# Layer-norm statistics from pairs of chunks, gate matmuls in pairs, and 4 KB state rows, in a two-layer hybrid decoder step

### What does this kernel compute?

```python
def layer_norm(x, g, b):
    mu = jnp.mean(xf, axis=-1, keepdims=True)
    var = jnp.mean(jnp.square(xf - mu), axis=-1, keepdims=True)
    return (xf - mu) * lax.rsqrt(var + LN_EPS) * g + b
...
def gla_mixer(x, s0, w_in, w_gate_up, b_gate, norm_g, w_o):
    q, k, v, r, gl = split(x @ w_in)
    g = jax.nn.log_sigmoid(gl @ w_gate_up + b_gate) / GLA_TAU
    o, s = gla_core(q * dk ** -0.5, k, v, g, s0)      # S_t = diag(exp(g_t)) S_{t-1} + k_t^T v_t;  o_t = q_t S_t
    o = o * lax.rsqrt(jnp.mean(jnp.square(o), axis=-1, keepdims=True) + RMS_EPS) * norm_g
    return (o * jax.nn.silu(r)) @ w_o, s
...
for i in range(2):                                   # layer 0: GLA, layer 1: gated short convolution
    h = gla_mixer(x) if i == 0 else conv_mixer(x)    # conv: (bg * conv3(cg * h)) @ w_out
    x = layer_norm(ALPHA * x + h, ln1_g[i], ln1_b[i])
    x = layer_norm(ALPHA * x + jnp.square(jax.nn.relu(x @ w_up[i])) @ w_down[i], ln2_g[i], ln2_b[i])
```

### What was edited?

- Statistics: GpSimd adds two chunks of z (without the bias) into one bf16 chunk in the lower half of the tile's xb, and two f32 squares, which ScalarE now writes in the upper half of xb, into one bf16 chunk. The mean takes four matmuls in a row at the tile's last chunk, the variance four, one per pair; both come three steps after the chunk instead of two.
- Bias: the mean of the bias is computed once at the start with a small f32 matmul; the bias less its mean is the scalar of VectorE's subtraction, and the mean of the bias is added as ScalarE squares the mean.
- Normalisation starts a step later, and for the first three norms its 8 chunks spread over 10 steps.
- Gates: the gate weights and the low-rank input are held twice, on partitions 0 to 15 and 32 to 47, and two heads' gate matmuls are issued one after the other, on different rows, in two of the sixteen steps instead of four.
- States are stored partition-major in DRAM, so a row of a transfer is 4 KB instead of 1 KB.

```diff
-LIN_END = len(LIN) + 18
+LIN_END = len(LIN) + 19
+
+
+def lag_of(ln, c):
+
+    return 5 + (c if ln == 3 else 5 * c // 4)
...
-    sg = din("sg", (NSEQ, 4, 128, 256))
+    sg = din("sg", (NSEQ, 128, 4, 256))
...
+    zsqf = [[at("zsqf%d_%d" % (t, i), (128, 512), F32, XB + 8192 * t + 4096 + 2048 * i) for i in range(2)] for t in range(4)]
+    onesf = at("onesf", (128, 128), F32, XF + 45056 + 512)
+    absum = at("absum", (128, 3), F32, XF + 45056 + 1024)
...
-    wg = at("wg", (16, 512), F32, LNR)
+
+    wg = at("wg", (48, 512), F32, LNR)
...
-    glw = at("glw", (128, NCH, 16), BF16, LNR + 3072)
+    glw1 = at("glw1", (128, NCH, 16), BF16, LNR + 3072)
+    glw = at("glw", (128, NCH, 48), BF16, LNR + 6144)
...
+    abc = lambda ln, c: prx[:, 52 + 8 * ln + c:53 + 8 * ln + c]
+    mab = lambda ln: prx[:, 76 + ln:77 + ln]
...
-        pe.wait_ge(*s_glw.got())
+        pe.wait_ge(*s_glw2.got())
+        pe.wait_ge(*s_abs.got(2))
+        pe.matmul(pb[7][:, 0:3], lhsT=onesf[:], rhs=absum[:], start=True, stop=True).then_inc(*s_mabp.tick())
+        held[7] = s_abc.got()
...
-                if k < 4:
+                if k in (0, 2):
                     if k == 0:
                         pe.wait_ge(*s_glT.got(u))
-                    b = rot % 3
-                    rot += 1
-                    claim(b)
-                    pe.matmul(pb[b][:, :], lhsT=wg[:, k * 128:(k + 1) * 128], rhs=glT[:, :], start=True,
-                              stop=True).then_inc(*s_gtp.tick(u, k))
-                    held[b] = s_e1.got(u, k)
+                    claim(rot % 3)
+                    claim((rot + 1) % 3)
+                    for h in (k, k + 1):
+                        b = rot % 3
+                        rot += 1
+                        q = 32 * (h % 2)
+                        pe.matmul(pb[b][:, :], lhsT=wg[q:q + 16, h * 128:(h + 1) * 128], rhs=glT[q:q + 16, :], start=True,
+                                  stop=True).then_inc(*s_gtp.tick(u, h))
+                        held[b] = s_e1.got(u, h)
...
-        kln = 0
         for i in range(LIN_END):
             if i < len(LIN):
                 name, t, m = LIN[i]
@@ -551,40 +571,40 @@
             for ln, t in LN_TILES:
                 name = LN_NAME[ln]
                 if t == SMP:
-                    if POS[name, t, 0] + 2 != i:
+                    if POS[name, t, 0] + 3 != i:
                         continue
-                    bm = 6 + kln % 2
-                    claim(bm)
                     claim(5)
                     pe.wait_ge(*s_zb.got(ln, t, 0))
                     pe.wait_ge(*s_zsq.got(ln, t, 0))
                     z2 = zsq[0][:, :].rearrange("p (c n) -> p c n", c=NCH)
                     for c in range(NCH):
-                        pe.matmul(pb[bm][:, 0:NS], lhsT=ones_ln[:], rhs=xb[t][:, c, :], start=(c == 0), stop=(c == NCH - 1))
+                        pe.matmul(pb[5][:, 0:NS], lhsT=ones_ln[:], rhs=xb[t][:, c, :], start=(c == 0), stop=(c == NCH - 1))
                     for c in range(NCH):
-                        ins = pe.matmul(pb[5][:, 0:NS], lhsT=ones_ln[:], rhs=z2[:, c, :], start=(c == 0), stop=(c == NCH - 1))
+                        ins = pe.matmul(pb[5][:, NS:2 * NS], lhsT=ones_ln[:], rhs=z2[:, c, :], start=(c == 0), stop=(c == NCH - 1))
                     ins.then_inc(*s_stat.tick(ln, t, 7))
+                    held[5] = s_d.got(ln, t, 7)
                 else:
-                    c = i - 2 - POS[name, t, 0]
-                    if not 0 <= c < NCH:
+                    c = i - 3 - POS[name, t, 0]
+                    if c not in (1, 3, 5, 7):
                         continue
-                    bm = 6 + kln % 2
-                    if c == 0:
+                    bm = 6 + t % 2
+                    if c == 1:
+                        claim(5)
+                    if c == NCH - 1:
                         claim(bm)
-                        claim(5)
-                    pe.wait_ge(*s_zb.got(ln, t, c))
-                    pe.matmul(pb[bm][:, :], lhsT=ones_ln[:], rhs=xb[t][:, c, :], start=(c == 0), stop=(c == NCH - 1))
-                    pe.wait_ge(*s_zsq.got(ln, t, c))
-                    pe.matmul(pb[5][:, :], lhsT=ones_ln[:], rhs=zsq[c % 2][:, :], start=(c == 0),
+                        pe.wait_ge(*s_zb.got(ln, t, c))
+                        for p in range(4):
+                            pe.matmul(pb[bm][:, :], lhsT=ones_ln[:], rhs=xb[t][:, p, :], start=(p == 0), stop=(p == 3))
+                    pe.wait_ge(*s_zsp.got(ln, t, c))
+                    pe.matmul(pb[5][:, :], lhsT=ones_ln[:], rhs=zsq[c // 2 % 2][:, :], start=(c == 1),
                               stop=(c == NCH - 1)).then_inc(*s_stat.tick(ln, t, c))
                     if c < NCH - 1:
                         continue
-                held[5] = s_var.got(ln, t)
-                held[bm] = s_d.got(ln, t, 7)
-                kln += 1
+                    held[5] = s_var.got(ln, t)
+                    held[bm] = s_d.got(ln, t, 7)
 
     def mean_bank(ln, t):
-        return pb[6 + (5 * ln + t) % 2]
+        return pb[5] if t == SMP else pb[6 + t % 2]
...
-                if k < 4:
+                for h in {0: (0, 1), 2: (2, 3)}.get(k, ()):
                     b, rot = rot % 3, rot + 1
-                    gi = 4 * u + k
+                    gi = 4 * u + h
                     if gi >= 2:
                         act.wait_ge(*s_scan.got(gi - 2))
-                    act.wait_ge(*s_gtp.got(u, k))
-                    act.activation(out=e1[gi % 2][:, :], in_=pb[b][:, :], func=AF.Exp, scale=-1.0, bias=nbg(k)).then_inc(*s_e1.tick(u, k))
-                    act.wait_ge(*s_e1.got(u, k))
+                    act.wait_ge(*s_gtp.got(u, h))
+                    act.activation(out=e1[gi % 2][:, :], in_=pb[b][:, :], func=AF.Exp, scale=-1.0, bias=nbg(h)).then_inc(*s_e1.tick(u, h))
+                for h in {0: (0, 1), 2: (2, 3)}.get(k, ()):
+                    gi = 4 * u + h
+                    act.wait_ge(*s_e1.got(u, h))
                     act.activation(out=e1[gi % 2][:, :], in_=e1[gi % 2][:, :], func=AF.Ln, bias=1.0).then_inc(*s_sp.tick(gi))
...
+                if ln and t < SMP:
+                    ins = act.activation(out=r[:, 0:nn], in_=mean_bank(ln, t)[:, 0:nn], func=AF.Square, bias=mab(ln - 1))
+                else:
+                    ins = act.activation(out=r[:, 0:nn], in_=mean_bank(ln, t)[:, 0:nn], func=AF.Square)
+                ins.then_inc(*s_msq.tick(ln, t))
...
-                c = i - 6 - ln_last(ln, t)
-                if not 0 <= c < NCH:
-                    continue
-                act.wait_ge(*s_n.got(ln, t, c))
-                if ln < 3:
-                    act.activation(out=xb[t][:, c, :], in_=xf[t][:, c, :], func=AF.Identity, scale=ln_g(ln, c),
-                                   bias=ln_b(ln, c)).then_inc(*s_lxb.tick(ln, t, c))
-                else:
-                    act.activation(out=xf[t][:, c, :], in_=xf[t][:, c, :], func=AF.Identity, scale=ln_g(ln, c),
-                                   bias=ln_b(ln, c)).then_inc(*s_y.tick(t, c))
+                for c in [c for c in range(NCH) if ln_last(ln, t) + lag_of(ln, c) + 2 == i]:
+                    act.wait_ge(*s_n.got(ln, t, c))
+                    if ln < 3:
+                        act.activation(out=xb[t][:, c, :], in_=xf[t][:, c, :], func=AF.Identity, scale=ln_g(ln, c),
+                                       bias=ln_b(ln, c)).then_inc(*s_lxb.tick(ln, t, c))
+                    else:
+                        act.activation(out=xf[t][:, c, :], in_=xf[t][:, c, :], func=AF.Identity, scale=ln_g(ln, c),
+                                       bias=ln_b(ln, c)).then_inc(*s_y.tick(t, c))
...
                 if t == SMP:
-                    act.wait_ge(*s_stat.got(ln, 3, 6))
+                    act.wait_ge(*s_stat.got(ln, 3, 5))
                     act.activation(out=zsq[0][:, :].rearrange("p (c n) -> p c n", c=NCH), in_=xf[t],
                                    func=AF.Square).then_inc(*s_zsq.tick(ln, t, 0))
                 else:
                     if m >= 2:
-                        act.wait_ge(*s_stat.got(ln, t, m - 2))
-                    elif t:
-                        act.wait_ge(*s_stat.got(ln, t - 1, 6 + m))
-                    elif ln:
-                        act.wait_ge(*s_stat.got(ln - 1, SMP, 7))
+                        act.wait_ge(*s_zsp.got(ln, t, (m - 2) // 2 * 2 + 1))
+                    elif ln == 2 and t == 0:
+                        act.wait_ge(*s_tl.got(3, 7))
                     if ln:
-                        ins = act.activation(out=zsq[m % 2][:, :], in_=xf[t][:, m, :], func=AF.Square, bias=ab(ln - 1, m))
+                        ins = act.activation(out=zsqf[t][m % 2][:, :], in_=xf[t][:, m, :], func=AF.Square, bias=ab(ln - 1, m))
                     else:
-                        ins = act.activation(out=zsq[m % 2][:, :], in_=xf[t][:, m, :], func=AF.Square)
```

(108 more changed lines are left out.)

### What did one profiled run look like?

How to read it: one execution, slowest core, us unless ns; L and a number is a source line. 1 busy time by engine, 2 the same in 40 slices (tenths; PEclk the granted TensorE clock), 3 DMA queues, 4 the chain that set the end, 5 groups by cost and what they waited for, 6 DMA issues and landing times.

```text
span 1635.8 us, 25878 instructions; the slowest of 8 cores (1632.2 to 1635.8 us)
## 1 busy us (share of the span) xinstructions
PE 1548.6 (95%) x8718; PEld 732.3 (45%) x8718; DVE 866.4 (53%) x1358; ACT 572.8 (35%) x940; POOL 259.4 (16%) x266
## 2 busy tenths in 40 slices
PE   5999988999999999999999999999999999999994
PEld 1444544444444444444444445444444444444442
DVE  2455655558644443443657655568644443443557
ACT  2466683146510301302455322256401302202555
POOL 2100101332000000000444000165000000000443
PEclk9999999999999999999999999999999999999997
DMA  9333016995331133033006000190333033000112
GB/s 146 51 78 52 3 52 181 228 246 86 52 52 26 27 53 52 0 52 52 1 1 104 1 1 7 13 144 1 52 52 51 3 52 52 1 1 1 52 53 110
DMA packets 48673, 91.75 MB, mean 56 GB/s; under 512 B 2960, under 2 KB 22544, under 8 KB 46496
## 3 DMA queue, kind: packets, MB, share of 16 engines
q0 software_dynamic: 27760, 54.69, 22.7%
q1 hardware_dynamic: 20784, 35.40, 7.0%
HBM read 127.07 MB, written 17.70 MB: 89 GB/s over the span
## 4 chain that ended last, share of the span: by engine, by line
PE 77%; DVE 9%; issue 6%; DMA 4%; ACT 3%; POOL 1%; DVEq 1%; ACTq 0%; SPq 0%; POOLq 0%
PE pb L525 60%; PE pb L379 3%; DVE xf L1002 3%; PE pb L440 2%; DMA ring<-gla_w_in 2%; PE pb L530 2%; DVE xf L1012 2%; PE pb L369 1%; PE pb L482 1%; PE pb L576 1%; DMA S<-sg 1%; PE pb L578 1%; POOL xb L1170 1%; ACT sqt L759 1%; DVE hq L1029 1%
## 5 line engine op out<-in xcount | busy, mean ns | idle before, releaser
L525 PE MATMUL pb<-xb,ring 128*128 128x512 bf16 x2816 | 613.5, 379 | 4.5 <-DVE hq L1076 4.5
L525 PE MATMUL pb<-hq,ring 128*128 128x512 bf16 x2560 | 571.6, 379 | 0.0
L525 PEld LDWEIGHTS pb<-xb,ring 128*128 128x128 bf16 x2816 | 274.5, 98 | 334.6 <-issue 5.9
L525 PEld LDWEIGHTS pb<-hq,ring 128*128 128x128 bf16 x2560 | 249.9, 98 | 298.6 <-issue 0.2
L759 ACT ACTIVATE sqt<-pb 128x512 f32<-128x512 f32 x264 | 156.5, 595 | 582.2 <-PE pb L525 571.2
L1029 DVE SCALAR_TENSOR_TENSOR hq<-pb,sqt 128x512 bf16<-128x512 f32 x264 | 182.2, 691 | 247.3 <-ACT sqt L759 247.3
L1043 DVE TENSOR_TENSOR xf<-xf,pb 128x512 f32<-128x512 f32 x198 | 135.9, 686 | 179.4 <-PE pb L525 174.0
L1170 POOL TENSOR_SCALAR xb<-xf,prx 128x512 bf16<-128x512 f32 x96 | 151.6, 1582 | 293.9 <-DVE xf L1043 270.7
L1047 DVE SCALAR_TENSOR_TENSOR xf<-xf,prx,pb 128x512 f32<-128x512 f32 x96 | 71.7, 747 | 75.3 <-PE pb L525 75.1
L775 ACT ACTIVATE zsq<-xf,prx 128x512 bf16<-128x512 f32 x96 | 69.1, 722 | 96.9 <-DVE xf L1043 66.2
L1012 DVE TENSOR_TENSOR xf<-xf,rst 128x512 f32<-128x512 f32 x128 | 95.2, 745 | 0.0
(11 more groups left out here) (173 smaller groups left out, 1094.5 us busy)
## 6 DMA issues: line engine op xcount, KB each, us to landing
ring<-mlp_w_up POOLq DMA_DIRECT2D x8, 2048.0 KB, 19.7
ring<-mlp_w_down POOLq DMA_DIRECT2D x8, 2048.0 KB, 17.7
S<-sg SPq DMA_DIRECT2D x16, 512.0 KB, 8.7
xf<-xt SPq DMA_DIRECT2D x4, 2048.0 KB, 16.9
gs<-S SPq DMA_DIRECT2D x16, 512.0 KB, 11.9
yt<-xf SPq DMA_DIRECT2D x8, 1024.0 KB, 3.9
ring<-conv_w_in POOLq DMA_DIRECT2D x3, 2048.0 KB, 18.0
xb<-xt POOLq DMA_DIRECT2D x4, 1024.0 KB, 12.4
```

The lines of the kernel that those rows point to most:

```text
L525: ins = pe.matmul(pb[b][:, :], lhsT=wts(name)[:, c, m * 128:(m + 1) * 128], rhs=src[:, c, :], start=(c == 0), stop=(c == NCH - 1))
```

### What were the times without the change?

| what | before |
|---|---|
| time, median of 3 runs (lowest to highest) | 1638.87 us (1637.13 to 1665.12) |
| the profiled execution's own time | 1636.82 us |
| its span on the slowest core | 1635.8 us |
| TensorE busy | 1548.6 us, 95% |
| VectorE busy | 866.4 us, 53% |
| ScalarE busy | 572.8 us, 35% |
| GpSimd busy | 259.4 us, 16% |
| GpSimd's cast of a chunk with bias (L1170) | 96 times, mean 1582 ns |
| GpSimd's f32 subtraction of two operands (L1122) | 16 times, mean 1096 ns |
| TensorE's waits for loads of the states | 0.7 us |
| mean granted TensorE clock | 0.988 to 0.991 on the eight cores |

### What was predicted before the run?

The prediction took TensorE to bound the kernel, busy 1548.6 of 1635.8 us. It summed 27.5 (matmuls) + 7 (waits) + 4 (gates) + 0.5 (states) - 2 (tail) = 37 us saved, giving 1602 us, range 1590 to 1618.

### Did it help?

The edit saved 0.85% of the run time.

| what | before | after |
|---|---|---|
| time, median | 1639.13 us | 1625.03 us |
| ratio to before, 95% interval | | 0.9915 (0.9901 to 0.9930) |
| span of the slowest core in the profile | 1635.8 us | 1622.0 us |
| TensorE busy | 1548.6 us | 1510.9 us |
| mean granted TensorE clock, by core | 0.988 to 0.991 | 0.983 to 0.986 |

The account below looks back on a forecast made before the run.

Parts of the forecast that it names:

- 27.5 us for 128 matmuls less: Layer norm statistics on TensorE: half of the 256 full-width matmuls go, at about 0.215 us each, giving 27.5 us.
- 7 us of old waits: TensorE's idle time before the statistics matmuls (15.2 us, sample tile 6.6): claiming the mean bank later gives 7 us back.
- 4 us for gates: Sixteen gates take 17 us; pairs overlapping wholly on separate rows would save 8 us, of which 4 were counted.
- 0.5 us for states: TensorE waited 0.7 us for states; the longer rows of their transfers give 0.5 us.
- 2 us of tail: After the last matmul, a GpSimd add and the mean burst lengthen the tail by about 2 us.
- even 1.6 us each fits in the 3.9 us that a pair then has: GpSimd's two adds per pair replace two casts of 1.58 us; even at 1.6 us each they fit in 3.9 us.
- The rival named for slower: GpSimd's two-operand adds take twice the cast, 6.3 us per pair against 3.9, ending at 1684 us; slower by over 2%: 0.05.

### Why was the prediction wrong?

The forecast was 1602 us, within 1590 to 1618; measured was 1625.03. Its sum was 27.5 us for 128 matmuls less, 7 us of old waits, 4 us for gates, 0.5 us for states, less 2 us of tail.

**Main cause.** In the layers that end in a norm, GpSimd's new adds of two f32 operands and VectorE's multiply by the reciprocal root, which also reads two operands from SBUF, hold each other up. Where they meet, the multiply takes 1.45 us instead of 0.68, and the add 1.72 instead of 1.27; the multiply's mean over its 128 uses rose from 745 to 837 ns. VectorE works there without a gap, so the next chunk of z is late, GpSimd's sum with it, and TensorE waits 19.6 us for sums of squares that it did not wait for before. With the multiply reading its second operand from PSUM (leaving out the scaling) and all else the same, the multiply's mean was 677 ns, the adds' 1.27 us, and the kernel took 1611.25 us, 13.8 us less; TensorE's waits for GpSimd's sums fell from 21.9 to 11.7 us. So the collision costs 13.8 us, more than half of the 23 us that were missing. That figure may somewhat overstate its share of them: the multiply had lost some time to GpSimd before the change too (a mean of 745 ns, against 677 here).

The Trainium skill's page "SBUF — State Buffer", section "Who interferes with whom", says that a VectorE instruction with two SBUF inputs contends with a GpSimd instruction that reads SBUF, and that one of the two then waits for the other. The trace agrees for the two-operand adds: the multiply that began at 369.75 us ended 0.55 us after the add that ended at 370.65. It does not for operations of GpSimd on one operand: in a run that had these in place of the adds, a multiply beside one of 1.56 us (370.22 to 371.78 us) lost 0.2 us and ended inside it, at 371.45. The forecast had no term for such a wait.

**Step that failed first: "even 1.6 us each fits in the 3.9 us that a pair then has."** This step let GpSimd's two adds for a pair of chunks cost nothing, since they take less than TensorE's two steps. That compares GpSimd's rate alone with TensorE's. GpSimd's adds did come in at 1.33 and 1.40 us and did fit the rate. (The old cast was priced at 1.58 us for every layer; in wo, which has no bias, it took 0.63 us, so there GpSimd's work per pair doubled.) But the question at a tile's start is when the sum arrives: z, then two operations of GpSimd, against a fixed lag of three steps. Length counts there as well. With copies of one operand (0.65 us each; half of each sum left out) in place of the adds the kernel took 1605.55 us, 5.7 us less than with undisturbed adds of 1.27 us. Collision and length together are thus 19.5 of the 23 us. And with operations on one operand of 1.6 us each it took 1622.76 us, though the multiply's mean was then 711 ns. A pair had no room of 3.9 us; it had what VectorE's backlog left of the lag.

**Step that failed second: 7 us of old waits are gained back.** The waits for the mean bank did vanish, as argued. But before the change TensorE waited 21.8 us ahead of the statistics (15.2 and 6.6), and after it 26.8 (19.7, 2.3 and 4.8). This is the same failure as the first: with the copies in place of the adds these waits came to 11.4 us, 10 us less than before the change, so the 7 us were there to be had if the sums had come in time.

**Third: gates.** The forecast gained 4 us by issuing two heads' gate matmuls together. That two of them on separate rows overlap was right: their busy time fell from 17.8 to 9.0 us. But the wo layer began only 0.4 us earlier, and the sample tile's projection ahead of it began no earlier (195.8 to 198.3 us over the eight cores, before 195.0 to 197.7). With the gates one by one the kernel took 1626.55 us, no difference that can be told from 1625.03. The stretch from the second gate tile to that projection, after and then before; the columns are its length in us, the busy time of TensorE's matmuls, its weight loads, VectorE, ScalarE and GpSimd, the granted clock, the DMA share and GB/s:

```profile
57.20:197.40 140.20, 128.08 (x785) 66.70 (x800) 81.34 (x151) 85.69 (x173) 13.87 (x14) 0.94 0.20 39
```

```profile
56.60:197.40 140.80, 133.57 (x799) 66.33 (x799) 81.51 (x151) 86.63 (x173) 13.88 (x14) 0.98 0.21 38
```

TensorE shows 5.5 us less busy time, part of it records that this trace lacks (785 matmuls, 799 before), and the stretch is 0.6 us shorter. TensorE now stands for the copy of v (three waits of 7.2 us in all, against 2.1 before), since the gates of two heads take two of the three banks at once; with the gates one by one the wait was 2.1 us again. During and after the longest of these waits, 3.49 us, the granted clock was at the lower level, 1.2 GHz (0.50 from 113.6 to 120.4 us):

```profile
115.95 1.86 PE L387 MATMUL pb<-ring,xb 128*128 128x512 bf16 x4 [3.49 <-DVE vt L886]
```

```profile
113.60:120.40 6.80, 4.22 (x18) 2.24 (x20) 5.53 (x10) 2.41 (x4) 2.07 (x2) 0.50 0.00 1
```

By an estimate summed over slices of the trace, the lower level held for 17 us of the stretch on this core, against 7 us on the slowest core before. No run separates what the waits and the clock cost there.

**What was right.** The saving per matmul: two steps follow each other in 3.67 us where they took 4.32 (3.89 with their share of the mean's burst). The 0.7 us of waits for loads of the states are gone. The tail, forecast 2 us longer, is 2.5 longer. The setup stayed nearly hidden behind the weight loads: the second tile starts at 57.2 us, before at 56.6. The rival named for slower, adds at twice the cast, did not come about; the adds were slowed by a neighbour, not by their own operands.

**What the other suspects are worth.** VectorE also waits for the squared mean of a tile, 33.6 us in 16 waits, because the norm is now asked for in the very step in which TensorE issues the last statistics. With the norm one step later the kernel took 1621.99 us, some 3 us less, with 7 us of new waits elsewhere on TensorE. ScalarE waits 60.7 us for GpSimd to free the f32 squares; with a second set of buffers those waits vanished and the kernel took 1624.01 us: nothing that can be told. One more loss stands in the trace and was not in the forecast: ahead of its linear steps TensorE waited 9.4 us for VectorE, before 4.5; it still did so (9.0 us) with the multiply reading from PSUM. That the rest of the gap is made up of these and of the lower clock is not shown one by one.

### What carries over to other kernels?

Work moved to an idle engine is not free if it holds up an engine that has no gap there. Look for instructions of VectorE with two SBUF operands next to new two-operand work of GpSimd, and put one operand in PSUM or count the collision in. Price moved work by when its result arrives against the lag that is set for it, at the busiest place of its neighbours, and not by its rate against the mean step. And the longest new wait in the list can be worthless (60.7 us on ScalarE), while a line whose mean rose by 92 ns is the cause.

### What did the runs show of the hardware?

- A two-operand add of GpSimd and a two-operand multiply of VectorE in SBUF wait for each other nearly to the other's end (0.68 to 1.45 us, 1.27 to 1.72 us); with one of VectorE's operands in PSUM the multiply takes 672 to 681 ns and the add of z 1264 to 1288 ns over all their uses.
- GpSimd's operations on one operand hold VectorE up far less: beside a bias add of 1.56 us the multiply took 0.88 us, at most 1.03.
- Two f32 gate matmuls of 16 rows on separate row groups took 1.06 us together (61.92 less 60.86), as long as one alone before.
- After two waits of TensorE in the linear layers (1.48 and 2.50 us, ending at 886.8 and 891.2 us) the granted clock fell to the lower level, 1.2 GHz, on five of the eight cores; on the slowest core the window from 891.8 to 895.2 us shows 0.50. The same came near 1100 us on four cores, behind waits of 1.53 and 1.97 us on the slowest. The kernel before, with waits of 1.88 and 2.17 us on its slowest core at the first of these places, shows the lower level there on two cores (near 906 us), and at the second on none. So where the clock fell, part of what the waits cost was paid after them.
